# Compressed attention: distances accumulated in PSUM, exponentials reading PSUM, and two jobs moved to VectorE

## The chip, the cores and the metric

The kernel runs as one program on one core of a Trainium2 chip. The core has five engines that run side by side and meet at semaphores: TensorE (PE; its weight loads are listed as PEld), VectorE (DVE), ScalarE (ACT), GpSimd (POOL) and SyncE (SP, which issues transfers). The metric is the device time of one execution in microseconds (us); lower is better.

## The reference, cut to what matters

The program is a two-layer decoder trunk of 1024 positions. The change touches one stage of layer 1, the compressed branch of its sparse attention: 16 heads in 2 groups attend to 63 compressed blocks.

```python
s = jnp.einsum('bghtd,bgcd->bghtc', q, k_cmp).astype(jnp.float32) * NSA_HEAD_DIM ** -0.5
dist = (pos[:, :, None] - pos[:, end_idx][:, None, :]).astype(jnp.float32)
s = s - slopes[None, :, :, None, None] * dist[:, None, None]
s = jnp.where(valid, s, NEG_INF)
m = jnp.max(s, axis=-1, keepdims=True)
p = jnp.where(valid, jnp.exp(s - m), 0.0)
p = p / jnp.maximum(jnp.sum(p, axis=-1, keepdims=True), 1e-20)
o = jnp.einsum('bghtc,bgcd->bghtd', p.astype(v_cmp.dtype), v_cmp)
```

The output `o` is weighted by a gate of each head and position. The probabilities `p`, summed over the heads of a group, choose 8 of 16 blocks for the next branch.

## The kernel before, in words

The stage is the function `compressed`. It stands between the projection of layer 1 and the branch of selected blocks (names `nsaatt_`). It begins and ends with a barrier of all engines, so nothing of another stage runs beside it, apart from two large loads (`near`, `window`) that are issued as it begins and that the following work needs. The heads go in 8 pairs, i = 0 to 7; a pair covers 1024 queries as 8 tiles of 128 rows. `W` is 63, and a head's row of 63 stands in a row of 64. Each engine has its program written out in order, and semaphores join them. For pair i:

- PE `score_pair(i)` makes 8 products, 128 columns each, into `s_ps[i % 2]`, two PSUM banks (L2613). The keys are scaled so that the distance can be added as it is and multiplied by the head's slope later.
- DVE `shift(i)` adds the distances `near_cmp` to the scores, from PSUM into `e` in SBUF (L2688), takes the maximum of each row (L2691) and multiplies it by the slope into `bias` (L2694).
- ACT `exps(i)` makes 16 exponentials of 63 columns in place in `e`, each with its sum (L2653).
- DVE `normalise(i)` masks the first tile (L2701), sums it anew, inverts the sums, makes `weight` (inverse times gate, L2705) and `p` (L2709).
- POOL makes `p_gated`, `e` times `weight` (L2597), and after `p` adds the two heads of the pair into `p_sum` (L2605).
- PE `turn_pair(i)` transposes `p_gated` into `t_ps` (L2623), ACT copies that to `p_cols` (L2674), PE `values(i)` multiplies by the values into `o_ps` (L2632), and ACT `outputs(i)` copies the result to `o_all` (L2659).

`e`, `p`, `p_gated` and `s_ps` have two buffers each. PE runs score 0, score 1, and then for each i score i+2, values i-1, turn i. ACT runs exponentials i+1, outputs i-1, copies i. DVE runs shift i+1, normalise i, and then some work for the choice: after i = 4 `choose(0)` for the first group (L2721 to L2734), after i = 5 and i = 6 two long `leave_out` additions each (L2553), and after i = 7 `add_last` (L2717) and `choose(1)`. The first `shift` waits for `small_here`, the load of `near_cmp` and the slopes.

Of the kernel before, what the change touches and what calls it, by code (L numbers as in the profile page):

```python
# [2557 lines left out]
def compressed(nc, q_cols, k_cmp_pair, v_cmp_pair, near_cmp, seen_cmp, fixed, free, slopes, small_here, near_here, gates, near, chosen,  # L2558
# [6 lines left out]
    PER_GROUP_PAIRS = PAIRS // KV_GROUPS  # L2565
    with Phase(nc, "cmpatt") as ph:
# [19 lines left out]
        with nc.Block() as block:
            @block.gpsimd
            def _(pool):
# [3 lines left out]
                for i in range(PAIRS):  # L2592
                    b, total_of = i % 2, p_sum[:, i // PER_GROUP_PAIRS, :, 1:W + 1]
                    pool.wait_ge(weighted, i + 1)
                    if i >= 2:
                        pool.wait_ge(turned, 2 * (i - 1))
                    pool.tensor_tensor(p_gated[:, b, :, :, 0:W], e[:, b, :, :, 0:W], over(weight[:, b].unsqueeze(3), SHAPE),  # L2597
                                       ALU.mult).then_inc(gated, 1)
# [47 lines left out]
            def _(act):  # L2646
                def exps(i):
                    act.wait_ge(shifted, i + 1)
                    if i >= 2:
# [6 lines left out]
                def outputs(i):  # L2656
                    for half in range(2):
                        act.wait_ge(valued, 2 * i + half + 1)
                        act.activation(o_all[:, i * SEQ + half * BANK:i * SEQ + (half + 1) * BANK], o_ps[half][:, :],  # L2659
                                       ACT.Copy).then_inc(out_ready, 1)  # L2660
# [14 lines left out]
                outputs(PAIRS - 1)  # L2675

            @block.vector
            def _(dve):
# [312 lines left out]
```

## Time and profile before

| what | value |
|---|---|
| time, median of 3 runs | 2247.51 us (2247.35 to 2253.42) |
| time of the profiled execution | 2250.12 us |
| span of the profiled execution | 2248.3 us, 30272 instructions |
| busy in the whole span: PE, DVE, ACT, POOL | 1981.4, 948.3, 698.9, 456.5 us |

The span runs from the first to the last instruction, and the time of the profiled execution is 1.8 us more than it. All places in the trace below are in us from the start of the span. The stage takes the stretch from 1263.4 to 1341.9.

### The profile page before, as it was taken

The numbers are of one execution on the slowest core, as the hardware profiler recorded it, in microseconds if no ns is written. First come the engines' busy times: TensorE is split into PE (matmuls) and PEld (weight loads), VectorE is DVE, ScalarE is ACT, GpSimd is POOL, SyncE is SP. The second block draws the span as 40 slices with busy tenths as digits, with TensorE's granted clock in tenths as the row PEclk, the third lists the DMA queues.
The fourth block names the chain that finished last, engine by engine and source line by source line (L and its number), as shares of the span: only waits on it lengthen the run. The fifth ranks groups of instructions, "written<-read, shape, count | busy, mean of one in ns | idle before, by whom it ended". The sixth has DMA issues, their size and how long they took to land. (4 is left out here: it accounts for less than half of the span.)

```text
span 2248.3 us, 30272 instructions
## 1 busy us (share of the span) xinstructions
PE 1981.4 (88%) x11225; PEld 1261.9 (56%) x11225; DVE 948.3 (42%) x2302; ACT 698.9 (31%) x1761; POOL 456.5 (20%) x617
## 2 busy tenths in 40 slices
PE   6998859999969989859999768999999996999986
PEld 3444426655566756545655435666666555756764
DVE  3896874533252112104223486666664225211111
ACT  4013555531101111112122566666765110111111
POOL 0001003321022212110000255454544002121211
PEclk9999969999979999989999978999999996999999
DMA  5000010121387999836000200001001117799993
GB/s 216 0 0 0 0 47 20 39 88 66 153 362 286 383 348 379 312 88 190 1 0 1 78 1 11 10 11 48 20 11 42 75 66 319 256 381 358 362 339 109
DMA packets 80889, 307.77 MB, mean 137 GB/s; under 512 B 18353, under 2 KB 23496, under 8 KB 63847
## 3 DMA queue, kind: packets, MB, share of 16 engines
q1 hardware_dynamic: 66342, 272.23, 31.2%
q0 software_dynamic: 14400, 33.59, 6.0%
q8 instruction: 92, 1.51, 0.3%
q14 instruction: 55, 0.44, 0.1%
HBM read 276.75 MB, written 47.89 MB: 144 GB/s over the span
## 5 line engine op out<-in xcount | busy, mean ns | idle before, releaser
L1693 PEld LDWEIGHTS experts_gu_ps<-experts_x_cols,moew_w 128*128 128x128 f32 x1920 | 221.1, 195 | 16.4 <-issue 16.4
L1693 PE MATMUL experts_gu_ps<-experts_x_cols,moew_w 128*128 128x128 f32 x1920 | 225.1, 279 | 4.6 <-DVE experts_x_cols L1779 4.6
L1108 POOL TENSOR_SCALAR nsaatt_probs<-nsaatt_probs,nsaatt_inv,trunk_gates_or_logits 128x384 f32<-128x384 f32 (+7 forms) x256 | 185.6, 739 | 201.2 <-DVE nsaatt_inv L1135 201.2
L1826 DVE TENSOR_TENSOR experts_sig<-experts_gu_ps,experts_sig 128x256 f32<-128x256 f32 x50 | 21.2, 425 | 389.3 <-ACT experts_sig L1791 389.3
L1079 ACT ACTIVATE nsaatt_probs<-nsaatt_probs,nsaatt_bias 128x384 f32<-128x384 f32 (+7 forms) x256 | 169.0, 667 | 9.4 <-DVE nsaatt_bias L1130 9.3
L1037 PE MATMUL nsaatt_turn<-trunk_ident,nsaatt_probs 128*128 128x128 f32 x912 | 123.8, 279 | 23.5 <-DVE nsaatt_probs_cols L1001 9.2
L1705 PE MATMUL experts_gu_ps<-moew_w,experts_x_cols 128*64 128x512 f32 x384 | 110.1, 653 | 38.7 <-issue 38.7
L1027 PE MATMUL nsaatt_scores<-layer_k_cols,trunk_x_rows 64*128 64x384 f32 (+3 forms) x640 | 129.9, 517 | 14.4 <-DVE nsaatt_top L1121 13.0
L1791 ACT ACTIVATE experts_sig<-experts_gu_ps 128x256 f32<-128x256 f32 x50 | 19.2, 384 | 382.2 <-PE experts_gu_ps L1693 243.9
L1083 ACT ACTIVATE nsaatt_probs_cols<-nsaatt_turn 128x512 f32<-128x512 f32 (+1 forms) x204 | 96.3, 514 | 117.8 <-PE nsaatt_turn L1037 116.5
L1037 PEld LDWEIGHTS nsaatt_turn<-trunk_ident,nsaatt_probs 128*128 128x128 f32 x912 | 97.3, 141 | 57.4 <-issue 37.8
L1050 PE MATMUL nsaatt_values<-nsaatt_probs_cols,layer_v_rows 128*64 128x128 f32 x1824 | 114.0, 276 | 0.0
L1615 POOL DMA_INDIRECT moe_x<-h_rows,moe_index x50 | 51.6, 1032 | 304.2 <-PE experts_x_ps L1674 284.4
L1050 PEld LDWEIGHTS nsaatt_values<-nsaatt_probs_cols,layer_v_rows 128*64 128x64 f32 x1824 | 98.5, 137 | 25.8 <-issue 20.2
L2187 PE MATMUL nsain_q_ps<-l1b_w_in,l1b_h_cols 128*128 128x512 f32 x256 | 111.7, 594 | 0.0
L1735 PE MATMUL experts_y_ps<-moew_w,experts_hid 128*128 128x512 f32 x240 | 108.1, 593 | 2.0 <-DVE trunk_x_rows L1854 2.0
L268 DVE SCALAR_TENSOR_TENSOR l0a_conv<-layer_v_rows,l0a_taps,l0a_conv 128x1024 f32<-128x1024 f32 x87 | 104.8, 1283 | 0.0
L1705 PEld LDWEIGHTS experts_gu_ps<-moew_w,experts_x_cols 128*64 128x64 f32 x384 | 35.1, 150 | 110.9 <-issue 110.9
L561 DVE TENSOR_TENSOR trunk_x_rows<-out_acc,trunk_x_rows 128x512 f32<-128x512 f32 x32 | 22.1, 692 | 171.8 <-PE out_acc L489 171.8
L1027 PEld LDWEIGHTS nsaatt_scores<-layer_k_cols,trunk_x_rows 64*128 64x128 f32 x640 | 54.3, 192 | 59.3 <-issue 36.2
L1795 ACT ACTIVATE trunk_x_rows<-experts_y_ps,moe_gates 128x512 f32<-128x512 f32 x50 | 34.4, 688 | 149.6 <-PE experts_y_ps L1735 80.7
L2187 PEld LDWEIGHTS nsain_q_ps<-l1b_w_in,l1b_h_cols 128*128 128x128 f32 x256 | 48.2, 190 | 58.0 <-issue 57.9
(416 smaller groups left out, 3497.5 us busy)
## 6 DMA issues: line engine op xcount, KB each, us to landing
moew_w<-in_moe_w_gate_dram SPq DMA_DIRECT2D x54, 1024.0 KB, 12.1
moew_w<-in_moe_w_up_dram SPq DMA_DIRECT2D x54, 1024.0 KB, 17.2
moew_w<-in_moe_w_down_dram SPq DMA_DIRECT2D x54, 1024.0 KB, 25.7
trunk_x_rows<-in_moe_w_gate_dram SPq DMA_DIRECT2D x10, 1024.0 KB
trunk_x_rows<-in_moe_w_up_dram SPq DMA_DIRECT2D x10, 1024.0 KB
trunk_x_rows<-in_moe_w_down_dram SPq DMA_DIRECT2D x10, 1024.0 KB
trunk_x_rows<-in_x_dram SPq DMA_DIRECT2D x16, 512.0 KB, 8.4
h_rows<-out_h_rows SPq DMA_DIRECT2D x16, 512.0 KB, 2.6
```

The source lines that it names most:

```text
L268: ins = dve.scalar_tensor_tensor(out=to, in0=shifted, scalar=w, in1=to, op0=ALU.mult, op1=ALU.add)
L1027: last = pe.matmul(scores_of(s, r, h)[:, lo:hi], st["q"][h], br["k"][h](lo, hi), start=True, stop=True)
L1037: last = pe.transpose(t_ps[n % TURNS][:, (h * (hi - lo) + b - lo) * P:(h * (hi - lo) + b - lo + 1) * P], part(s, r, h)[:, b * P:(b + 1) * ...
L1050: last = pe.matmul(o_ps[h * V_DIM:(h + 1) * V_DIM, 0:P], br["v"][h](b), turned_probs[:, n % PT_BUFS, at:at + P], start=(r == 0 and b == 0) ...
L1079: act.activation(part(s, r, h), part(s, r, h), ACT.Exp, bias=bias[:, b, i:i + 1], scale=steps[s]["scale"][h], accum_out=total[:, b, i:i + ...
L1083: return act.activation(to, source, ACT.Copy)
L1108: pool.tensor_scalar(part(s, r, h), part(s, r, h), inv[:, s % BUFS, i:i + 1], 1.0 if gate is None else gate[h], ALU.mult, ALU.mult).then_i ...
L1615: pool.indirect_dma_start(out=x_rows[:, s, :], out_offset=None, in_=h_dram, in_offset=bass.IndirectOffsetOnAxis(ap=rows.bitcast(U32), axis=0),
L1693: last = pe.matmul(to, wm[:, c, half * P:(half + 1) * P], x_cols[:, b, c, :], start=(c == 0), stop=(c == CHUNKS - 1))
L1705: last = pe.matmul(gu_ps[b][mine, :].rearrange("p (k f) -> p k f", k=2), x_cols[:, b, c, mine], w[s][:, GATE:UP + 1, c * HIDDEN:(c + 1) * ...
L1735: last = pe.matmul(y_ps[half][:, :], hid[:, b, c * P:(c + 1) * P], wm[:, c, half * BANK:(half + 1) * BANK], start=(c == 0), stop=(c == 1))
L2187: last = pe.matmul(to, h_cols[:, c, t * P:(t + 1) * P], w_in[:, c, lo:hi], start=(c == 0), stop=(c == CHUNKS - 1))
```

## The change

The distances no longer come in by an addition of DVE. For each half of a pair's scores, PE first multiplies `near_cmp` by the identity matrix into PSUM, 504 columns with each row of 63 written twice for the two heads, and the four products of queries and keys, now of 2 times 63 columns, are accumulated on it. `s_ps` then holds the shifted scores. DVE takes the maximum from PSUM (`peak` in place of `shift`), and ACT's exponentials read PSUM and write `e`. PE's next use of the buffer now waits for the exponentials instead of DVE's addition. The first product of all waits for `small_here`. DVE makes `p_gated` ahead of `p`, and POOL keeps only the additions into `p_sum`. The copies of the output go from ACT to DVE, behind `normalise(i)`; those of the last pair stand behind `choose(1)`.

```diff
@@ score_pair, PE
+                def add_in_place(i, half, rows, start):
+                    grid = s_ps[i % 2][:, half * BANK:(half + 1) * BANK].rearrange("p (t h w) -> p t h w", t=TILES // 2, h=2)
+                    return pe.matmul(grid[:, :, :, 0:W], ident[:, :], over(rows, (P, TILES // 2, 2, W)), start=start, stop=not start)
+
                 def score_pair(i):
+                    if i == 0:
+                        pe.wait_ge(small_here, 32)
                     if i >= 2:
-                        pe.wait_ge(taken, i - 1)
-                    for t in range(TILES):
-                        last = pe.matmul(s_ps[i % 2][:, t * P:(t + 1) * P], q_cols[:, i * SEQ + t * P:i * SEQ + (t + 1) * P],
-                                         k_cmp_pair[:, i // PER_GROUP_PAIRS].rearrange("p h c -> p (h c)"), start=True, stop=True)
+                        pe.wait_ge(exped, EXPS * (i - 1))
+                    for half in range(2):
+                        add_in_place(i, half, near_cmp[:, 4 * half:4 * half + 4, :].unsqueeze(2), True)
+                        for t in range(4 * half, 4 * half + 4):
+                            last = pe.matmul(s_ps[i % 2][:, t * P:(t + 1) * P].rearrange("p (h w) -> p h w", h=2)[:, :, 0:W],
+                                             q_cols[:, i * SEQ + t * P:i * SEQ + (t + 1) * P],
+                                             k_cmp_pair[:, i // PER_GROUP_PAIRS, :, 0:W], start=False, stop=t % 4 == 3)
                     last.then_inc(scored, 1)
@@ exps, ACT
-                            act.activation(e[:, i % 2, t, h, 0:W], e[:, i % 2, t, h, 0:W], ACT.Exp, scale=SLOPES[2 * i + h],
+                            act.activation(e[:, i % 2, t, h, 0:W], s_ps[i % 2][:, (2 * t + h) * HD:(2 * t + h) * HD + W], ACT.Exp, scale=SLOPES[2 * i + h],
                                            bias=bias[:, i % 2, t, h:h + 1], accum_out=total[:, i % 2, t, h:h + 1]).then_inc(exped, 1)
@@ peak in place of shift, and outputs, DVE
-                    dve.tensor_tensor(rows, s_ps[b][:, :].rearrange("p (t h w) -> p t h w", t=TILES, h=2)[:, :, :, 0:W],
-                                      over(near_cmp[:, :, :].unsqueeze(2), SHAPE), ALU.add).then_inc(taken, 1)
-                    dve.wait_ge(taken, i + 1)
-                    mine.link(dve.tensor_reduce(top[:, :, :], rows, X_AXIS, ALU.max))
+                    mine.link(dve.tensor_reduce(top[:, :, :], s_ps[b][:, :].rearrange("p (t h w) -> p t h w", t=TILES, h=2)[:, :, :, 0:W],
+                                                X_AXIS, ALU.max))
...
+                def outputs(i):
+                    for half in range(2):
+                        dve.wait_ge(valued, 2 * i + half + 1)
+                        dve.tensor_copy(o_all[:, i * SEQ + half * BANK:i * SEQ + (half + 1) * BANK], o_ps[half][:, :]).then_inc(out_ready, 1)
@@ normalise, DVE
                     dve.tensor_tensor(weight[:, b], total[:, b], gates[:, 2 * i:2 * i + 2, 0, :].rearrange("p h t -> p t h"),
                                       ALU.mult).then_inc(weighted, 1)
+                    dve.wait_ge(weighted, i + 1)
+                    if i == 0:
+                        dve.wait_ge(cleared, 2)
+                    if i >= 2:
+                        dve.wait_ge(turned, 2 * (i - 1))
+                    dve.tensor_tensor(p_gated[:, b, :, :, 0:W], rows, over(weight[:, b].unsqueeze(3), SHAPE), ALU.mult).then_inc(gated, 1)
                     if i >= 2:
                         dve.wait_ge(added, 2 * (i - 1))
                     dve.tensor_tensor(p[:, b, :, :, 0:W], rows, over(total[:, b].unsqueeze(3), SHAPE), ALU.mult).then_inc(p_ready, 1)
@@ main loop, DVE
                     normalise(i)
+                    if i:
+                        outputs(i - 1)
                     if i == PER_GROUP_PAIRS:
                         dve.wait_ge(added, 2 * PER_GROUP_PAIRS)
                         choose(0)
...
                 dve.wait_ge(added, 2 * PAIRS)
                 choose(1)
+                outputs(PAIRS - 1)
```

Two places show the order that follows. First PE at the beginning of the stage, in the program before: `cmpatt_s_ps` are the scores (`score_pair`), `cmpatt_t_ps` the transposes, `cmpatt_o_ps` the products with the values; the number behind the x counts the instructions of a row.

```order
L2613 MATMUL cmpatt_s_ps<-layer_o_all,trunk_x_rows 128x128 x24
L2623 MATMUL cmpatt_t_ps<-trunk_ident,cmpatt_p_gated 128x128 x8
L2613 MATMUL cmpatt_s_ps<-layer_o_all,trunk_x_rows 128x128 x8
L2632 MATMUL cmpatt_o_ps<-cmpatt_p_cols,layer_o_all 128x512 x2
L2623 MATMUL cmpatt_t_ps<-trunk_ident,cmpatt_p_gated 128x128 x8
```

The same engine in the changed program, from the scores of pair 2 (`l1d_small` holds `near_cmp`):

```order
L2628 MATMUL cmpatt_t_ps<-trunk_ident,cmpatt_p_gated 128x128 x8
L2607 MATMUL cmpatt_s_ps<-l1d_small,trunk_ident 128x8x63
L2617 MATMUL cmpatt_s_ps<-layer_o_all,trunk_x_rows 128x2x63 x4
L2607 MATMUL cmpatt_s_ps<-l1d_small,trunk_ident 128x8x63
L2617 MATMUL cmpatt_s_ps<-layer_o_all,trunk_x_rows 128x2x63 x4
L2637 MATMUL cmpatt_o_ps<-cmpatt_p_cols,layer_o_all 128x512 x2
L2628 MATMUL cmpatt_t_ps<-trunk_ident,cmpatt_p_gated 128x128 x8
```

Eight products became ten, two of them 504 columns wide, and the order of scores, values and transposes is as it was.

Second, DVE for one pair in the middle of the stage, before: from the addition of one pair's distances to the next pair's.

```order
L2688 TENSOR_TENSOR cmpatt_e<-cmpatt_s_ps,l1d_small 128x16x63
L2691 TENSOR_REDUCE cmpatt_top<-cmpatt_e 128x16
L2694 TENSOR_TENSOR cmpatt_bias<-cmpatt_top,l1c_slopes 128x16
L2701 TENSOR_TENSOR cmpatt_e<-cmpatt_e,l1d_small 128x2x63
L2702 TENSOR_REDUCE cmpatt_total<-cmpatt_e 128x2
L2703 TENSOR_SCALAR cmpatt_total<-cmpatt_total 128x16
L2704 RECIPROCAL cmpatt_total<-cmpatt_total 128x16
L2705 TENSOR_TENSOR cmpatt_weight<-cmpatt_total,trunk_gates_or_logits 128x16
```

`p` (L2709) follows that. In the changed program a pair reads:

```order
L2683 TENSOR_REDUCE cmpatt_top<-cmpatt_s_ps 128x16
L2687 TENSOR_TENSOR cmpatt_bias<-cmpatt_top,l1c_slopes 128x16
L2699 TENSOR_TENSOR cmpatt_e<-cmpatt_e,l1d_small 128x2x63
L2700 TENSOR_REDUCE cmpatt_total<-cmpatt_e 128x2
L2701 TENSOR_SCALAR cmpatt_total<-cmpatt_total 128x16
L2702 RECIPROCAL cmpatt_total<-cmpatt_total 128x16
L2703 TENSOR_TENSOR cmpatt_weight<-cmpatt_total,trunk_gates_or_logits 128x16
L2710 TENSOR_TENSOR cmpatt_p_gated<-cmpatt_e,cmpatt_weight 128x16x63
L2713 TENSOR_TENSOR cmpatt_p<-cmpatt_e,cmpatt_total 128x16x63
L2693 COPY layer_o_all<-cmpatt_o_ps 128x512 x2
```

One long instruction left DVE's list at the head of the pair; three came in behind `weight`, one of them for the next transposes and two for the pair before.

## Rows read from the trace of the kernel before

**Rows 1.** Windows: stretch, length, busy PE, PEld, DVE, ACT, POOL, then PE clock, DMA.
```profile
1269.60:1304.70 35.10, 22.38 (x117) 17.31 (x116) 23.81 (x45) 34.53 (x181) 21.88 (x13) 0.81 0.19 77
1304.70:1312.10 7.40, 5.06 (x30) 3.37 (x28) 7.12 (x32) 6.28 (x31) 4.51 (x3) 1.00 0.01 3
1312.10:1331.10 19.00, 8.15 (x22) 4.30 (x20) 18.47 (x22) 14.12 (x72) 12.01 (x6) 0.64 0.00 0
1331.10:1337.50 6.40, 4.74 (x12) 2.04 (x12) 6.15 (x8) 2.23 (x6) 3.87 (x2) 0.73 0.00 0
1337.50:1341.90 4.40, 3.48 (x4) 0.97 (x4) 4.15 (x30) 1.76 (x4) 0.00 (x0) 0.61 0.00 0
```

**Rows 2.** Timeline of DVE: start, duration, what, idle before and its releaser.
```profile
1266.91 1.21 DVE L2688 TENSOR_TENSOR cmpatt_e<-cmpatt_s_ps,l1d_small 128x1008 f32<-128x1008 f32 x1 [4.41 <-DMA l1c_slopes<-masks]
...
1279.36 1.21 DVE L2688 TENSOR_TENSOR cmpatt_e<-cmpatt_s_ps,l1d_small 128x1008 f32<-128x1008 f32 x1 [1.82 <-POOL cmpatt_p_gated L2597]
...
1281.93 0.28 DVE L2701 TENSOR_TENSOR cmpatt_e<-cmpatt_e,l1d_small 128x126 f32<-128x126 f32 x1
...
1283.16 1.20 DVE L2709 TENSOR_TENSOR cmpatt_p<-cmpatt_e,cmpatt_total 128x1008 f32<-128x1008 f32 x1
```

**Rows 3.** Timeline of ACT: the first exponential, and one pair of the loop.
```profile
1269.61 0.35 ACT L2653 ACTIVATE cmpatt_e<-cmpatt_e,cmpatt_bias 128x63 f32<-128x63 f32 x1 [3.10 <-DVE cmpatt_bias L2694]
...
1282.05 0.35 ACT L2653 ACTIVATE cmpatt_e<-cmpatt_e,cmpatt_bias 128x63 f32<-128x63 f32 x1
...
1287.35 1.05 ACT L2659 ACTIVATE layer_o_all<-cmpatt_o_ps 128x512 f32<-128x512 f32 x2
1288.30 1.06 ACT L2674 ACTIVATE cmpatt_p_cols<-cmpatt_t_ps 128x512 f32<-128x512 f32 x2
1289.26 0.34 ACT L2653 ACTIVATE cmpatt_e<-cmpatt_e,cmpatt_bias 128x63 f32<-128x63 f32 x1
```

**Rows 4.** Timeline of PE: last work ahead of the stage, then products at either clock.
```profile
1261.83 0.66 PE L2222 MATMUL nsain_turn<-trunk_ident,nsain_twice 128*128 128x128 f32 x4 [0.88 <-DVE nsain_twice L2362]
...
1287.08 1.95 PE L2613 MATMUL cmpatt_s_ps<-layer_o_all,trunk_x_rows 128*128 128x128 f32 x16
1288.93 1.98 PE L2632 MATMUL cmpatt_o_ps<-cmpatt_p_cols,layer_o_all 128*128 128x512 f32 x4
...
1299.79 1.09 PE L2623 MATMUL cmpatt_t_ps<-trunk_ident,cmpatt_p_gated 128*128 128x128 f32 x8 [0.59 <-POOL cmpatt_p_gated L2597]
...
1321.67 3.78 PE L2632 MATMUL cmpatt_o_ps<-cmpatt_p_cols,layer_o_all 128*128 128x512 f32 x4 [0.82 <-ACT cmpatt_p_cols L2674]
```

**Rows 5.** Windows: PE's busy time and granted clock around two of its pauses.
```profile
1274.00:1279.30 5.30, 0.00 (x0) 0.00 (x0) 2.30 (x6) 5.30 (x34) 2.73 (x2) 0.50 0.44 185
1279.30:1282.00 2.70, 2.68 (x13) 2.68 (x14) 2.57 (x4) 2.18 (x8) 2.46 (x2) 0.50 0.00 0
1284.00:1290.00 6.00, 5.69 (x33) 3.81 (x32) 3.97 (x10) 6.00 (x31) 4.58 (x3) 1.00 0.00 0
...
1294.00:1296.00 2.00, 2.00 (x11) 2.00 (x10) 1.90 (x5) 2.00 (x8) 1.41 (x2) 0.50 0.01 4
```

**Rows 6.** Timeline: POOL's additions, and DVE's long additions in two places.
```profile
1286.06 2.60 POOL L2605 TENSOR_TENSOR cmpatt_p_sum<-cmpatt_p_sum,cmpatt_p 128x504 f32<-128x504 f32 x2
...
1305.49 1.32 DVE L2722 TENSOR_TENSOR cmpatt_score<-cmpatt_fours,cmpatt_p_sum 128x128 f32<-128x128 f32 x1
...
1317.01 4.56 DVE L2553 TENSOR_TENSOR l1c_chosen<-l1c_near,l1c_left_out 128x1024 f32<-128x1024 f32 x2
...
1362.66 0.54 DVE L2553 TENSOR_TENSOR l1c_chosen<-l1c_near,l1c_left_out 128x384 f32<-128x384 f32 x1
```

**Rows 7.** Groups of instructions by form: prices taken from other stages (busy, mean ns).
```profile
L2272 ACT ACTIVATE nsain_square<-nsain_rows 128x256 f32<-128x256 f32 x8 | 3.3, 418 | 0.0
L2287 ACT ACTIVATE nsain_rows<-nsain_kv_ps 128x256 f32<-128x256 f32 x8 | 3.1, 383 | 28.6 <-PE nsain_kv_ps L2187 28.6
L1001 DVE COPY nsaatt_probs_cols<-nsaatt_turn 128x512 f32<-128x512 f32 x56 | 38.5, 688 | 14.6 <-PE nsaatt_turn L1037 14.1
```

More of the change, by code:

```diff
@@ L2565, in compressed @@
     PER_GROUP_PAIRS = PAIRS // KV_GROUPS
+    EXPS = 2 * TILES
     with Phase(nc, "cmpatt") as ph:
@@ L2581, in compressed @@
         o_ps = [ph.ps(f"o_ps{i}") for i in range(2)]
-        (cleared, scored, taken, own, shifted, exped, weighted, p_ready, gated, added, turned, copied, valued, out_ready) = (
-            ph.sem(n) for n in ("cleared", "scored", "taken", "own", "shifted", "exped", "weighted", "p_ready", "gated",
+        (cleared, scored, own, peaked, exped, weighted, p_ready, gated, added, turned, copied, valued, out_ready) = (
+            ph.sem(n) for n in ("cleared", "scored", "own", "peaked", "exped", "weighted", "p_ready", "gated",
                                 "added", "turned", "copied", "valued", "out_ready"))
@@ L2593, in _ @@
                     b, total_of = i % 2, p_sum[:, i // PER_GROUP_PAIRS, :, 1:W + 1]
[L2594 to L2598, printed above, removed]
                     if i == PAIRS - 1:
@@ L2647, in exps @@
                 def exps(i):
-                    act.wait_ge(shifted, i + 1)
+                    act.wait_ge(peaked, i + 1)
                     if i >= 2:
+                        act.wait_ge(gated, i - 1)
                         act.wait_ge(p_ready, i - 1)
@@ L2652, in exps @@
                         for h in range(2):
-                            act.activation(e[:, i % 2, t, h, 0:W], e[:, i % 2, t, h, 0:W], ACT.Exp, scale=SLOPES[2 * i + h],
+                            act.activation(e[:, i % 2, t, h, 0:W], s_ps[i % 2][:, (2 * t + h) * HD:(2 * t + h) * HD + W], ACT.Exp, scale=SLOPES[2 * i + h],
                                            bias=bias[:, i % 2, t, h:h + 1], accum_out=total[:, i % 2, t, h:h + 1]).then_inc(exped, 1)
[L2656 to L2660, printed above, removed]
                 flat = gates[:, :, :, :].rearrange("p h r t -> p (h r t)")
@@ L2679, in _, with peak @@
                 mine = Own(dve, own)
-                def shift(i):
+                def peak(i):
                     b = i % 2
-                    rows = e[:, b, :, :, 0:W]
                     dve.wait_ge(scored, i + 1)
+                    if i:
+                        dve.wait_ge(peaked, i)
+                    mine.link(dve.tensor_reduce(top[:, :, :], s_ps[b][:, :].rearrange("p (t h w) -> p t h w", t=TILES, h=2)[:, :, :, 0:W],
+                                                X_AXIS, ALU.max))
                     if i >= 2:
-                        dve.wait_ge(gated, i - 1)
-                        dve.wait_ge(p_ready, i - 1)
-                    dve.tensor_tensor(rows, s_ps[b][:, :].rearrange("p (t h w) -> p t h w", t=TILES, h=2)[:, :, :, 0:W],
-                                      over(near_cmp[:, :, :].unsqueeze(2), SHAPE), ALU.add).then_inc(taken, 1)
-                    dve.wait_ge(taken, i + 1)
-                    mine.link(dve.tensor_reduce(top[:, :, :], rows, X_AXIS, ALU.max))
-                    if i >= 2:
-                        dve.wait_ge(exped, 2 * TILES * (i - 1))
-                    dve.tensor_tensor(bias[:, b], top[:, :, :], over(slopes[:, 2 * i:2 * i + 2, 1].unsqueeze(1), (P, TILES, 2)),
-                                      ALU.mult).then_inc(shifted, 1)
+                        dve.wait_ge(exped, EXPS * (i - 1))
+                    dve.tensor_tensor(bias[:, b], top[:, :, :], over(slopes[:, 2 * i:2 * i + 2, 1].unsqueeze(1), (P, TILES, 2)),
+                                      ALU.mult).then_inc(peaked, 1)
+                def outputs(i):
+                    for half in range(2):
+                        dve.wait_ge(valued, 2 * i + half + 1)
+                        dve.tensor_copy(o_all[:, i * SEQ + half * BANK:i * SEQ + (half + 1) * BANK], o_ps[half][:, :]).then_inc(out_ready, 1)
                 def normalise(i):
@@ L2736, in _ @@
                 dve.wait_ge(small_here, 32)
-                shift(0)
+                peak(0)
                 for i in range(PAIRS):
                     if i + 1 < PAIRS:
-                        shift(i + 1)
+                        peak(i + 1)
                     if i == 0:
```

6 lines of the change are left out of this document (2 added, 4 removed).

## The prediction

> **What bounds the kernel now.** I read the windows first. The stage is a chain between two barriers, so a microsecond won or lost in it should reach the end. Read it in four stretches. From the first exponential to the first choice (35.1 us) ACT is busy 34.5 [rows 1]: it is the bound there. In the three stretches behind that, DVE is busy 7.1 of 7.4, 18.5 of 19.0, then 10.3 of 10.8 us [rows 1]: DVE is the bound, and ACT idles.
>
> Next the timelines. ACT's pair takes 7.21 us (1282.05 to 1289.26): 5.30 for sixteen exponentials, 0.95 for the output copies, 0.96 for the copies of the transposes [rows 3]. DVE waits at the head of a pair, 1.82 us, for POOL's gated product [rows 2], since it must not overwrite `e`; but in this stretch DVE runs ahead of ACT's end, so that wait alone is not worth its length.
>
> PE is nobody's bound before: a pair costs it 1.95 for scores, 1.98 for values and 1.09 for transposes at full clock [rows 4]. Its level moves, though: 0.50 (1.2 GHz) at 1274 to 1282 after a pause, 1.00 (2.4 GHz) from 1284 [rows 5]. The same two value products take 1.98 at one level and 3.78 at the other [rows 4].
>
> **The change, part by part.** Against the profiled execution: span 2248.3, time 2250.1.
>
> *Start.* Before, the scores of pairs 0 and 1 were ready when the small load landed at 1266.9, and the first exponential followed at 1269.61, 2.70 us later [rows 2, 3], of which the addition that goes is 1.25. Now PE waits for that load, and only then makes the scores. No row shows an identity product; nearest are the value products, 512 columns at 1.98 for two [rows 4], so two of 504 cost 1.95, and with the eight of before 3.9 at full clock, 7.6 at half (twice 1.95, and 3.72 by the other row). Then the maximum, the bias product and the handover, 2.70 - 1.25 = 1.45. First exponential after 5.35 to 9.05 us in place of 2.70: +2.65 to +6.35. Which end: PE's last work ends at 1262.5 [rows 4], and 4.4 us of pause follow. The clock was down to half in 1294 to 1296 after a pause of two us, and after the restart at 1279.3 it stayed half for at least 2.7 us, at full by 1284 [rows 5]. Four us at half do 2 us worth of work, the other 1.9 run at full: 5.9 us, so **+4.6**.
>
> *Loop up to the choice, before 35.1.* An exponential from PSUM: ACT's 256 columns cost 383 ns from PSUM and 418 from SBUF [rows 7]; 35 ns off 331 makes 16 of them 4.75, none off leaves 5.30. I take the middle, 5.05, since those rows carry no bias operand. ACT's pair becomes 5.05 + 0.96 = 6.0. DVE's becomes 1.23 for the maximum, 0.1 for the bias, 1.31 for the normalising (1281.93 to 1283.16 [rows 2] and a wait on itself), twice 1.15 for the products, and two copies of PSUM at 0.69 [rows 7], about 1.25 when they overlap: 6.2. PE's: 3.9 + 1.98 + 1.09 = 7.0 with its fill counted each time, somewhat less in a stream. There is also a chain over two pairs: end of exponentials i, scores i+2 (3.9), values i-1 (1.98), the second output copy on DVE (0.69), maximum and bias (1.45), exponentials i+2 (5.05): 13.1 or 6.55 a pair. All four lie between 6.0 and 7.0; I take 6.8 against 7.21.
>
> This is where the stall goes: scores i+2 now wait for the end of exponentials i, and values i-1 are queued behind them on PE, the output copies behind those on DVE, and the next maximum behind the copies. At the front that is visible. Exponentials 0 and 1 end at 10.1; scores 2 could begin only at 5.05, transposes 0 end at 10.05, copied at 11.2; exponentials 2 end at 16.25, and 3 and 4 at 23.05 and 29.85. The normalising, products and copies of pair 4 add 6.3 behind the maximum of pair 5: the choice begins at 36.15, **+1.0**. Bounds: exponentials of 4.75 and a pair of 6.3 give -1.0; scores 2 at half clock (+3.7), exponentials of 5.3 and a pair of 7.0 give +5.8.
>
> *First choice, 7.4.* Alone the same list takes 4.4 in the last stretch [rows 1]. The excess is POOL: DVE's additions of two SBUF operands are held while POOL runs; 128 columns at 1305.49 take 1.32 beside it, 384 columns later, with POOL at less, 0.54 [rows 6]. POOL keeps 2.60 of additions a pair [rows 6]; the copies (1.25) and a reduction (0.75) come first now, so some 0.6 remains: 5.0, **-2.4** (bound -3.0).
>
> *Pairs 5 and 6, 19.0.* A pair loses the 1.25 addition and gains 2.4 (gated product, copies). Its two long additions took 4.56 beside POOL [rows 6]; by 0.54 for 384 columns, 1536 columns alone are about 2.0. POOL's two additions begin when `p` is ready; the first hides behind the copies, the second falls between the long additions and holds the second of them 1.3: 3.3. Sum 1.33 + 1.31 + 2.3 + 1.25 + 3.3 = 9.5, twice 19.0: **0** (-2.6 without the hold).
>
> *End, 10.8.* 1.3 + 2.3 + 1.25 (copies 6) + 1.4 (last additions, no longer beside a gated product) + 4.4 + 1.3 (copies of pair 7, behind the choice, where ACT did them alongside): 11.95, **+1.15**.
>
> *Next stage.* PE's last product ends some 5 us ahead of the barrier, so the following scores begin at half clock; estimate from the price difference of one short group, **+0.5** (0 to 1.4).
>
> Sum +4.6 + 1.0 - 2.4 + 0 + 1.15 + 0.5 = +4.85: profiled 2255.0. The median of the runs lies 2.6 below the profiled time, so I forecast 2247.5 + 4.9 = **2252.4**. All low ends give 2.65 - 1.0 - 3.0 - 2.6 + 1.15 = -2.8 (2244.7), all high ends 6.35 + 5.8 - 2.4 + 1.15 + 1.4 = +12.3 (2259.8).
>
> One rule of the Trainium skill speaks against the change. The ten products now write rows of 63 columns with one left out between them, and no row here shows a product that writes so; the sum above takes them at the price of rows without gaps. The page "PSUM — Partial Sum Buffer", section Specifications (TRN2), says that any access pattern with gaps slows matmuls significantly, without a figure. By it the sum could only grow; what a doubling would do stands below as a rival.
>
> **The rivals.**
>
> *PE stays at half clock into the loop* (ends slower, by over 0.3%). Price: each pair whose scores run at half adds 3.7 to the chain that now passes through them. The forecast holds two us of that; two full pairs more make +7.4, 2259.8. For it: the clock fell after only two us of pause, and scores 2 begin after a pause while exponentials 0 run. Against: from pair 2 on PE has 7.0 us of work a pair and hardly a pause; before, 6.0 of 6 busy us held full level [rows 5]. It decides from the second pair at half rate on. 0.18.
>
> *Rows with gaps are slow.* If each of the ten products doubles, PE's pair is 10.9: +3.9 at the start, and 3.9 in each of pairs 2 to 5, +19.5, 2272. Already 40% more would pass 0.3%. Against: the products' own reading in runs is nothing new. 0.07.
>
> *The loop falls to DVE's own 6.2 and POOL holds nothing.* The low ends, -2.8 and a little less where the pair drops below 6.3: 2243 to 2245. For it: the three engines are then balanced. Against: the start cannot be better than +2.65, and it takes a full clock. 0.11.
>
> **How the numbers follow.** Forecast 0.64, rivals 0.18, 0.07, 0.11. Measurement can tell about 0.3%, 6.7 us, from no change. The forecast's own range is 2248 to 2256. Faster by that takes more than all low ends together, so half of the third rival's chance at most: 0.06. Slower: the first two rivals, and a tail of the forecast: 0.28. The rest, 0.66, is the same. The range runs from the low ends to the high ones, 2245 to 2260, and leaves out the slow rows and a bit on either side.
>
> **What would show it.** The changed profile should show PE idle to 1266.9, the first exponential near 1274, identity products near 0.95 each at full clock and the exponentials near 0.30; ACT starts of a pair 6.5 to 7 apart, with waits on PE; DVE without waits for POOL; the first choice near 5 us and begun near 1310; the stage's end near 1346. The prediction is wrong if the products with gaps cost more than the same columns without, if the clock is down for more than the first pair, or if DVE is held by POOL more than I counted.

## The result and the profile after

The changed kernel takes 2252.94 us (median of 22 runs, 2247.22 to 2256.99) against 2248.89 us (22 runs on the same chips): a ratio of 1.0017, 95% interval 1.0011 to 1.0024. That is 3.8 us more (2.5 to 5.4), within the 0.3% that were called "the same". The profiled execution took 2250.27 us with a span of 2248.4, as long as the profiled one of before. So one execution cannot show 4 us out of 2250; stretches of the stage can.

Windows of the changed kernel, the stretches that answer to [rows 1]; columns as there:

```profile
1275.50:1309.90 34.40, 31.37 (x168) 21.28 (x167) 29.62 (x53) 32.55 (x201) 11.15 (x9) 1.00 0.08 30
1309.90:1315.00 5.10, 5.10 (x27) 3.24 (x25) 4.85 (x31) 1.13 (x4) 1.49 (x2) 1.00 0.00 0
1315.00:1333.20 18.20, 9.68 (x25) 4.77 (x24) 17.66 (x26) 11.58 (x68) 6.61 (x4) 0.64 0.00 0
1333.20:1339.50 6.30, 5.16 (x12) 2.41 (x11) 6.03 (x13) 1.20 (x2) 0.00 (x0) 0.50 0.00 0
1339.50:1345.20 5.70, 1.50 (x3) 0.34 (x1) 5.42 (x32) 0.00 (x0) 0.00 (x0) 0.80 0.00 1
```

The loop takes 34.4 us instead of 35.1, the first choice 5.1 instead of 7.4, the two pairs behind it 18.2 instead of 19.0. All three are shorter. What is longer stands ahead of the first line and behind the last.

PE's timeline at the start of the stage, and one pair of the loop, against [rows 4]:

```profile
1268.40 2.05 PE L2607 MATMUL cmpatt_s_ps<-l1d_small,trunk_ident 128*128 128x504 f32 x2 [4.34 <-DMA l1c_slopes<-masks]
1270.24 1.91 PE L2617 MATMUL cmpatt_s_ps<-layer_o_all,trunk_x_rows 128*128 128x126 f32 x8
1271.95 1.12 PE L2607 MATMUL cmpatt_s_ps<-l1d_small,trunk_ident 128*128 128x504 f32 x2
...
1280.38 1.12 PE L2607 MATMUL cmpatt_s_ps<-l1d_small,trunk_ident 128*128 128x504 f32 x2 [2.94 <-ACT cmpatt_e L2659]
...
1291.28 1.02 PE L2607 MATMUL cmpatt_s_ps<-l1d_small,trunk_ident 128*128 128x504 f32 x2
1292.13 1.05 PE L2617 MATMUL cmpatt_s_ps<-layer_o_all,trunk_x_rows 128*128 128x126 f32 x8
...
1294.76 1.88 PE L2637 MATMUL cmpatt_o_ps<-cmpatt_p_cols,layer_o_all 128*128 128x512 f32 x4
1296.48 1.04 PE L2628 MATMUL cmpatt_t_ps<-trunk_ident,cmpatt_p_gated 128*128 128x128 f32 x8
1297.52 1.12 PE L2607 MATMUL cmpatt_s_ps<-l1d_small,trunk_ident 128*128 128x504 f32 x2
```

PE waits for the small load, makes the first half of pair 0 at half clock (2.05 and 1.91; granted clock 0.50 from 1266 to 1272, 1.00 from 1274) and the second at full. (The number behind the x counts records; an identity, score or value product stands as two, a transpose as one.) In the loop durations overlap, so read the starts: an identity product costs 0.85, four score products 0.89, two value products 1.72.

ACT's timeline, the first exponential, that of pair 2, and one pair of the loop, against [rows 3]:

```profile
1275.51 0.31 ACT L2659 ACTIVATE cmpatt_e<-cmpatt_s_ps,cmpatt_bias 128x63 f32<-128x63 f32 x1 [7.43 <-DVE cmpatt_bias L2687]
...
1285.69 0.53 ACT L2659 ACTIVATE cmpatt_e<-cmpatt_s_ps,cmpatt_bias 128x63 f32<-128x63 f32 x1
...
1298.94 0.31 ACT L2659 ACTIVATE cmpatt_e<-cmpatt_s_ps,cmpatt_bias 128x63 f32<-128x63 f32 x1 [0.50 <-DVE cmpatt_bias L2687]
1303.56 1.17 ACT L2672 ACTIVATE cmpatt_p_cols<-cmpatt_t_ps 128x512 f32<-128x512 f32 x2
1305.24 0.31 ACT L2659 ACTIVATE cmpatt_e<-cmpatt_s_ps,cmpatt_bias 128x63 f32<-128x63 f32 x1 [0.50 <-DVE cmpatt_bias L2687]
```

DVE's timeline against [rows 2, 6]: the heads of two pairs, a sum in the first choice, the long additions of pair 5, the last copies:

```profile
1297.32 1.20 DVE L2683 TENSOR_REDUCE cmpatt_top<-cmpatt_s_ps 128x16 f32<-128x1008 f32 x1
...
1303.64 1.20 DVE L2683 TENSOR_REDUCE cmpatt_top<-cmpatt_s_ps 128x16 f32<-128x1008 f32 x1
...
1310.68 1.05 DVE L2726 TENSOR_TENSOR cmpatt_score<-cmpatt_fours,cmpatt_p_sum 128x128 f32<-128x128 f32 x1
...
1321.14 2.96 DVE L2553 TENSOR_TENSOR l1c_chosen<-l1c_near,l1c_left_out 128x1024 f32<-128x1024 f32 x2
...
1343.91 1.29 DVE L2693 COPY layer_o_all<-cmpatt_o_ps 128x512 f32<-128x512 f32 x2
```

Sixteen exponentials take 4.62 us (1298.94 to 1303.56), and ACT, the bound before, now waits 0.5 in every pair, for DVE. DVE does not wait: its pair is 6.3 us of work without a gap, and POOL's gated product, for which it waited 1.82 at the head of a pair, is gone.

All runs in one table. Times are us from the start of POOL's first memset of the stage (1263.39 in the trace before, 1264.96 after) to the starts of: the first exponential, the two choices, DVE's first instruction of the next stage. "Next stage" runs from there to the first product of the output projection (1733.1 before, 1737.2 after); "clock" is PE's granted clock in its first 36 us by the windows view. The last column is the ratio of the times to the kernel before, with its interval. The other columns are of one execution each; those of e2 and e12 are the longest of their runs, that of e11 is the shortest of its.

| run | first exp | choice 1 | choice 2 | stage ends | next stage | clock | ratio |
|---|---|---|---|---|---|---|---|
| before | 6.22 | 41.35 | 74.13 | 79.29 | 390.4 | 0.76 | |
| after | 10.55 | 44.97 | 74.51 | 80.77 | 391.5 | 0.74 | 1.0017 [1.0011, 1.0024] |
| e1 | 7.11 | 42.84 | 72.38 | 78.64 | 392.4 | 0.79 | 0.9998 [0.9990, 1.0007] |
| e2 | 10.52 | 47.53 | 77.07 | 83.33 | 391.4 | 0.72 | 1.0002 [0.9993, 1.0010] |
| e3 | 10.15 | 44.61 | 74.14 | 79.29 | 390.6 | 0.78 | 1.0006 [0.9996, 1.0015] |
| e4 | 12.40 | 54.49 | 83.38 | 89.64 | 391.3 | 0.72 | 1.0049 [1.0034, 1.0063] |
| e5 | 10.21 | 42.58 | 72.85 | 78.01 | 388.6 | 0.86 | 0.9989 [0.9979, 0.9999] |
| e6 | 6.09 | 44.79 | 76.82 | 83.08 | 392.6 | 0.65 | 1.0019 [1.0009, 1.0030] |
| e7 | 7.11 | 41.58 | 71.08 | 77.35 | 392.5 | 0.66 | 1.0002 [0.9992, 1.0012] |
| e8 | 7.11 | 41.53 | 68.36 | 73.53 | 392.1 | 0.81 | 0.9983 [0.9972, 0.9993] |
| e9 | 8.74 | 43.22 | 70.07 | 75.23 | 388.6 | 0.86 | 0.9982 [0.9972, 0.9991] |
| e10 | 10.65 | 45.07 | 71.92 | 78.18 | 392.4 | 0.66 | 1.0003 [0.9992, 1.0014] |
| e11 | 8.81 | 43.13 | 72.70 | 78.96 | 390.6 | 0.78 | 1.0018 [1.0007, 1.0029] |
| e12 | 8.74 | 41.10 | 71.37 | 76.53 | 390.3 | 0.76 | 0.9986 [0.9976, 0.9996] |

In the two profiles the change costs 4.33 to the first exponential; the loop gives back 0.71, what lies between the choices 3.24; from the second choice on it costs 1.10, and the next stage 1.05. Stage +1.48, with the next +2.5: the low end of what the runs show.

### The profile page after: what moved, and what is told of

It is laid out like the page before. It is cut to its first block and busy times, and to the rows that moved or that the text cites. A ratio compares the mean times of both kernels' runs of the same rounds, so it can differ in the third digit from the quotient of the medians.

```text
span 2248.4 us, 30329 instructions
## 1 busy us (share of the span) xinstructions
PE 1993.9 (89%) x11257; PEld 1266.2 (56%) x11257; DVE 950.3 (42%) x2318; ACT 686.5 (31%) x1745; POOL 433.3 (19%) x609
## 5 line engine op out<-in xcount | busy, mean ns | idle before, releaser
L1795 ACT ACTIVATE trunk_x_rows<-experts_y_ps,moe_gates 128x512 f32<-128x512 f32 x50 | 34.4, 688 | 149.6 <-PE experts_y_ps L1735 77.8
```

## The experiments

All start from the changed kernel unless said otherwise.

**e1: products first, for the first two pairs.** A bank is begun by its first score product, and the distances are added last.

```diff
+ for i in range(2):
+     for half in range(2): products(i, half, True)
+ pe.wait_ge(small_here, 32)
+ for i in range(2):
+     distances(i, 0, False)
+     distances(i, 1, False).then_inc(scored, 1)
- score_pair(0)
- score_pair(1)
```

> Pairs 0 and 1 only: the products of q and k go into PSUM before the small load is waited for, and the identity products with the distances are added behind them; all other pairs as in the changed kernel. Theory 'late scores' (the start is longer because PE makes all ten products of a pair behind the load): first exponential about 3.5 us after PE is released, if its clock is full by then (two identity products 2.1, maximum, bias and handover 1.45), about 5.0 if it is at half; so 2 to 3.5 us less than the changed kernel, the stage's end as much earlier. Rival 'the loop takes it up' (a pipeline that starts earlier waits later): the first exponential is earlier, but the first choice begins within 1 us of where it did, counted from the start of the stage.

PE's timeline of e1:

```profile
1263.49 3.81 PE L2611 MATMUL cmpatt_s_ps<-layer_o_all,trunk_x_rows 128*128 128x126 f32 x32 [0.94 <-PEq L2170]
1267.13 3.57 PE L2607 MATMUL cmpatt_s_ps<-l1d_small,trunk_ident 128*128 128x504 f32 x8
1275.43 2.05 PE L2607 MATMUL cmpatt_s_ps<-l1d_small,trunk_ident 128*128 128x504 f32 x2 [4.73 <-ACT cmpatt_e L2671]
1277.27 1.83 PE L2611 MATMUL cmpatt_s_ps<-layer_o_all,trunk_x_rows 128*128 128x126 f32 x8
```

The first exponential is 3.44 us earlier: four fifths of the start's 4.33 are work made behind the load. The choice is only 2.13 earlier, since PE now pauses 4.73 us and scores pair 2 at half clock (2.05, 1.83). Both theories had a part of it. The time is back at that of before.

**e2: sixteen spare products during the wait for the load.**

```diff
  if i == 0:
+     for j in range(16):
+         pe.matmul(t_ps[j // 4 % 2][:, ...], ident, ident, start=True, stop=True)
      pe.wait_ge(small_here, 32)
```

> Sixteen spare products of the identity with itself into the PSUM tile of the transposes, while PE waits for the small load; they change no result. Theory 'clock' (2 us of the start are the half clock after a pause of 4.3 us): identity and score products of pair 0 run at the full-clock durations (1.05 for an identity product, 1.05 for four score products), first exponential 1.5 to 2 us earlier than in the changed kernel. Rival 'half clock whatever was done' (the level after the load is not set by the pause): no change of those durations, and at 16 times about 0.5 us at half clock the spare products end 4 us late.

PE's timeline of e2:

```profile
1270.48 5.44 PE L2612 MATMUL cmpatt_t_ps<-trunk_ident 128*128 128x128 f32 x32 [0.94 <-PEq L2170]
1275.75 1.02 PE L2607 MATMUL cmpatt_s_ps<-l1d_small,trunk_ident 128*128 128x504 f32 x2
1276.61 1.05 PE L2619 MATMUL cmpatt_s_ps<-layer_o_all,trunk_x_rows 128*128 128x126 f32 x8
...
1285.84 2.05 PE L2607 MATMUL cmpatt_s_ps<-l1d_small,trunk_ident 128*128 128x504 f32 x2 [2.96 <-ACT cmpatt_e L2661]
```

The durations came as the clock theory said (1.02 and 1.05), the gain did not: the spare products themselves ran mostly at half clock (5.44 for sixteen) and delayed pair 0 by 1.9, all that the clock gave. Then pair 2 was scored at half, and the loop took 37.0 us in place of 34.4. So in this execution it won nothing. Whether it fails in most is not shown: this one, 2259.0 us, is the longest of eleven (median 2249.5), and the ratio of the runs, 1.0002, lies below the changed kernel's with intervals that do not meet. At the same place of the stage the sixteen first products took 3.81 us in e1 and 5.44 in e9, so the spare products too may run at full clock in other executions.

**e3: the copies of pair 7 by ACT.** Only `outputs(PAIRS - 1)` moves from behind `choose(1)` to ACT's list.

> Only the two output copies of pair 7 go back to ACT, beside the second choice. Theory 'behind the choice' (the end of the stage is DVE's list): the stage ends 1.3 us earlier, right at the end of the second choice. Rival (something else holds the end, the barrier or the values of pair 7): less than 0.5 us.

The stage ends 1.48 earlier; 0.40 of that was there at the first exponential. The 1.08 left is the last copies' price, a little less than the 1.3 expected.

**e4: each identity product twice.**

```diff
+ pe.matmul(grid[:, :, :, 0:W], ident[:, :], ..., start=True, stop=True)
  add_in_place(i, half, near_cmp[...], True)
```

> Each identity product is made twice, the second over the first, so that the result is the same. Theory 'PE bounds the loop' (its records fill 1282 to 1314 us): a pair of the loop takes 2.1 us more than 6.3, and the start 2.1 to 4.2 us more; the stage in all +10 to +15. Theory 'DVE bounds the loop' with PE in slack: a pair at most 1 us more, and the stage +4 to +8, most of it in the start.

PE's timeline of e4, one pair from its value products to the next:

```profile
1293.20 1.88 PE L2640 MATMUL cmpatt_o_ps<-cmpatt_p_cols,layer_o_all 128*128 128x512 f32 x4
1294.92 1.04 PE L2631 MATMUL cmpatt_t_ps<-trunk_ident,cmpatt_p_gated 128*128 128x128 f32 x8
1295.79 1.02 PE L2616 MATMUL cmpatt_s_ps<-l1d_small,trunk_ident 128*128 128x504 f32 x2
...
1300.98 1.88 PE L2640 MATMUL cmpatt_o_ps<-cmpatt_p_cols,layer_o_all 128*128 128x512 f32 x4
```

And DVE's, an output copy:

```profile
1302.04 0.69 DVE L2696 COPY layer_o_all<-cmpatt_o_ps 128x512 f32<-128x512 f32 x1 [1.32 <-PE cmpatt_o_ps L2640]
```

A pair takes 7.78 us, and DVE waits 1.32 for PE in it; the stage is 8.9 longer, between the two theories. Neither number for the pair was right: the second identity product costs 2 x 0.85 in a stream, not 2.1, and a pair grew by 1.49. PE had 0.2 us of slack: its own pair by starts is 3.48 (four pieces, 1291.28 to 1294.76 above), 1.72 for the values and 0.87 for the transposes, 6.07 against DVE's 6.3.

**e11: no identity products.** The distances are left out; the score products start and stop by themselves.

> The changed kernel without the identity products, so the distances are left out of the scores (and the output is not the reference's); the score products still write rows with gaps and still wait as they did. Theory 'PE and DVE both stand at 6.1 to 6.3 a pair in the loop': with PE at 4.4 a pair, DVE alone sets it, at 6.2 to 6.3, and the loop gains less than 0.5 us in all, while the start gains about 2 to 3. Rival 'PE sets the loop': a pair falls to ACT's 5.7 or DVE's own sum, at least 0.3 us each. Rows with gaps: eight score products that write 63 of 64 columns take about what those of the kernel before took, 1.95 for sixteen; if they took much more, the gaps would be what costs.

PE's timeline of e11:

```profile
1295.73 2.05 PE L2616 MATMUL cmpatt_s_ps<-layer_o_all,trunk_x_rows 128*128 128x126 f32 x16 [1.30 <-ACT cmpatt_e L2658]
1297.62 1.89 PE L2636 MATMUL cmpatt_o_ps<-cmpatt_p_cols,layer_o_all 128*128 128x512 f32 x4
...
1302.03 2.05 PE L2616 MATMUL cmpatt_s_ps<-layer_o_all,trunk_x_rows 128*128 128x126 f32 x16 [1.31 <-ACT cmpatt_e L2658]
```

And the heads of two of DVE's pairs in it:

```profile
1295.52 1.20 DVE L2682 TENSOR_REDUCE cmpatt_top<-cmpatt_s_ps 128x16 f32<-128x1008 f32 x1
...
1301.81 1.20 DVE L2682 TENSOR_REDUCE cmpatt_top<-cmpatt_s_ps 128x16 f32<-128x1008 f32 x1
```

PE now waits 1.3 in every pair and the pair is still 6.29; first exponential to choice is 34.32 against 34.42. So DVE's list alone sets the loop. The start gains 1.74, a little under the 2 to 3 expected. The stage is 1.8 us shorter than after's; the time does not show it, though 1.0017 less 0.0008 is just within the interval.

**e5 and e6: one half of the change each.** e5 keeps the distances in PSUM and gives the gated products back to POOL and the copies to ACT. e6 starts from the kernel before and only makes those two moves.

```diff
# e5
+ pool.tensor_tensor(p_gated[...], e[...], over(weight[...], SHAPE), ALU.mult).then_inc(gated, 1)
- dve.tensor_tensor(p_gated[...], rows, over(weight[...], SHAPE), ALU.mult).then_inc(gated, 1)
+ act.activation(o_all[...], o_ps[half][:, :], ACT.Copy).then_inc(out_ready, 1)
- dve.tensor_copy(o_all[...], o_ps[half][:, :]).then_inc(out_ready, 1)
# e6: the same four lines with + and - exchanged, on the kernel before
```

> The changed kernel with the gated product back on POOL and all output copies back on ACT, so that only the distances in PSUM and the exponentials from PSUM stay of the change. Theory 'a sum of terms': start +4.4 as in the changed kernel; ACT's pair is 5.3 + 0.95 + 0.96 less what PSUM saves, about 6.9 where it was 7.21, so about -1.5 up to the first choice; the choice stays at 7.4, since POOL's gated product still holds DVE; DVE loses the 1.2 us addition in each of pairs 5, 6 and 7, -3.6 behind the choice, and has no copies of pair 7 at the end; stage -0.7 against before. Rival 'the gated product is needed on DVE' (POOL's product late, as before, holds the next exponentials): loop as before or longer, stage +2 or more.

> The kernel before with the gated products and the output copies moved to DVE, and nothing else: distances are still added by DVE. Theory 'a sum of terms': no change at the start; DVE's pair becomes 1.21 + 1.2 + 0.1 + 1.3 + 2.3 + 1.25 = 7.4 and bounds the loop, where ACT's 7.2 did: +1; first choice 5 us, -2.4; in pairs 5 and 6 DVE has 1.2 us each more than in the changed kernel, so 20.6 in place of 19.0, +1.6; end +2.4; stage +2 to +3 against before. Rival 'POOL was what held the loop': with POOL's product gone the loop falls below 7.0 a pair and the stage is not longer than before.

ACT's timeline of e5, the output copies of two pairs:

```profile
1298.09 1.34 ACT L2670 ACTIVATE layer_o_all<-cmpatt_o_ps 128x512 f32<-128x512 f32 x2
...
1304.62 1.49 ACT L2670 ACTIVATE layer_o_all<-cmpatt_o_ps 128x512 f32<-128x512 f32 x2
```

And DVE's, in the first choice:

```profile
1309.24 1.32 DVE L2734 TENSOR_TENSOR cmpatt_score<-cmpatt_fours,cmpatt_p_sum 128x128 f32<-128x128 f32 x1
...
1311.88 1.30 DVE L2736 TENSOR_TENSOR cmpatt_score<-cmpatt_score,l1d_small 128x128 f32<-128x128 f32 x1
```

With the distances alone the stage is 1.28 us shorter than before's in spite of the start, and the time is 0.11% shorter (0.01 to 0.21). ACT's pair is 6.53 where it was 7.21, by the 0.68 that sixteen exponentials cost less (4.62 for 5.30), and the loop is 2.76 shorter than before; more than expected, because the exponentials cost less than assumed. From the first choice to the end it is 2.51 shorter, not 3.6: only two of DVE's additions of distances stood there (pairs 6 and 7). The choice is back at 7.3 us, three short operations held for over a microsecond each.

The moves alone make the stage 3.79 longer, more than expected: DVE's pair is 7.34 (by the starts 1295.33 and 1302.67 of its additions) and sets the loop. The 3.56 that the loop lost come apart by DVE's starts: its maximum of pair 5 begins 1.12 later after the first exponential than before (32.58 against 31.46), and from there to the choice it takes 2.45 longer (6.12 against 3.67), since the gated product and the copies now stand there too. So the gain of the change is the distances in PSUM, and the moves spend it: from e5 to the changed kernel the loop is 2.04 longer and the end 1.10, what lies between the choices 0.72 shorter.

**e10: POOL's additions of pairs 4 to 6 left out.**

> The changed kernel without POOL's additions of pairs 4, 5 and 6 to the sums (left out altogether, so the second group's choices are not the reference's). Theory 'POOL holds DVE's additions of two SBUF operands': the two long additions behind pairs 5 and 6 fall from 2.96 to about 2.0 together, the short one of the first choice from 1.05 to 0.4, the stage 2.5 us shorter. Rival 'those additions cost that much by themselves': no change in them.

DVE's timeline of e10, at the places of 1310.68 and 1321.14 above:

```profile
1311.34 0.39 DVE L2729 TENSOR_TENSOR cmpatt_score<-cmpatt_fours,cmpatt_p_sum 128x128 f32<-128x128 f32 x1
...
1321.15 1.94 DVE L2553 TENSOR_TENSOR l1c_chosen<-l1c_near,l1c_left_out 128x1024 f32<-128x1024 f32 x2
```

1.05 became 0.39, 2.96 became 1.94, and the choices lie 26.85 us apart in place of 29.54: -2.7 as expected. POOL's additions hold DVE's. POOL's timeline of the changed kernel, the addition beside the one at 1310.68:

```profile
1310.21 1.26 POOL L2601 TENSOR_TENSOR cmpatt_p_sum<-cmpatt_p_sum,cmpatt_p 128x504 f32<-128x504 f32 x1
```

The page "SBUF — State Buffer" of the Trainium skill, section SBUF: two separate sides, calls the port pair that DVE's operations with two SBUF inputs share with GpSimd an exclusive lock; by that rule an addition waits out POOL's whole instruction. The trace agrees: POOL's addition ends at 1311.47, and DVE's, begun at 1310.68, ends 0.26 behind it, at 1311.73, where alone it takes 0.39.

**e7 and e8: a version that beats both.** e7 is e1 with sixteen spare products between the first two pairs and pair 2. e8 is e7 with the copies of pairs 4 to 7 by ACT.

```diff
  first_pairs()
+ spare(16)
# e8, DVE
- if i:
+ if 0 < i <= 4:
      outputs(i - 1)
# e8, ACT
+ if i - 1 >= 4:
+     outputs(i - 1)
```

> As the run with the products of pairs 0 and 1 first, and sixteen spare products of the identity with itself (into the PSUM tile of the transposes) between them and the scores of pair 2, where PE paused for 4.7 us and came back at half clock. Theory 'each pause is paid once, by the next products': the scores of pair 2 cost 3.5 in place of 5.4, the first choice begins 1.5 to 2 us earlier than in that run, the stage is 3.5 to 4 us shorter than the changed kernel's. Rival 'the loop is set by ACT and DVE there' (PE's half clock in pair 2 is hidden): less than 0.5 us against that run.

> The run before this one, and the output copies of pairs 4 to 7 back on ACT, which has idle time behind the first choice, while those of pairs 0 to 3 stay on DVE. Theory 'behind the first choice DVE is the bound': four pairs of copies of 1.25 less on DVE, so up to 5 us less than the run before this one, and the stage about 8 us shorter than the changed kernel's, 7 shorter than before's; the time 0.3% below before's. Rival 'the copies hide in DVE's waits there, or POOL's additions hold the long additions as much longer': 1.3 to 2.5 us less, that of the last pair and a bit.

e7 gets 1.26 of e1's loss in the loop back (34.47 from the first exponential to the choice), somewhat under the 1.5 to 2 expected; its stage is 3.4 shorter than after's. e8 takes 3.8 more off behind the first choice, short of the 5 at most. DVE's timeline of e8 shows why:

```profile
1327.76 1.22 DVE L2727 TENSOR_TENSOR cmpatt_e<-cmpatt_e,l1d_small 128x126 f32<-128x126 f32 x1
```

Without the copies ahead of them POOL's second addition reaches further: DVE's short product of pair 7 takes 1.22 where it is 0.29 in the changed kernel. The stage is 5.8 us shorter than before's, where 7 were expected. With 2244.57 us, ratio 0.9983 (0.9972 to 0.9993), e8 is below the kernel before, by 0.17% where 0.3% were expected, but by more than its interval.

**e9: nine spare products at the end of e8,** beside the second choice, into `s_ps[0]`.

> The run e8 with nine spare products of the identity with itself behind the values of pair 7, into a PSUM tile of the scores that is free by then, beside the second choice. Theory 'the next stage pays for PE's pause' (in the profiles so far the stage behind takes 388.6 to 392.6 us, and the more the longer its first 35 us are at half clock: 17 us at half in the shortest, 28 and more in the longest): PE starts the next stage at full clock and is at half for less of its first 35 us; that stage 1 to 3 us shorter than in e8 (392.1), this one unchanged. Rival 'the next stage pauses by itself': PE's own waits in its first 30 us take the clock down again whatever was done before; that stage within 0.5 us of e8's.

PE's timeline of e9 at the end of the stage:

```profile
1337.57 2.17 PE L2667 MATMUL cmpatt_s_ps<-trunk_ident 128*128 128x128 f32 x18
1340.18 0.71 PE L1027 MATMUL nsaatt_scores<-layer_k_cols,trunk_x_rows 64*128 64x128 f32 x8 [0.44 <-PEq L2587]
1341.81 1.99 PE L1027 MATMUL nsaatt_scores<-layer_k_cols,trunk_x_rows 64*128 64x512 f32 x8 [0.91 <-DVE nsaatt_top L1121]
```

The second of these groups in e8, and the same in e5:

```profile
1340.43 3.67 PE L1027 MATMUL nsaatt_scores<-layer_k_cols,trunk_x_rows 64*128 64x512 f32 x8 [0.91 <-DVE nsaatt_top L1121]
```

```profile
1345.34 1.99 PE L1027 MATMUL nsaatt_scores<-layer_k_cols,trunk_x_rows 64*128 64x512 f32 x8 [0.91 <-DVE nsaatt_top L1121]
```

The next stage begins at full clock (0.71) and takes 388.6 us where e8's took 392.1. But e8 begins it at full too (0.72) and falls to half only in the second group, and e5, which has no spare products at all, has the 0.71, the 1.99 and the 388.6 of e9. So the gain is there, but that the spare products made it is not shown. This execution's own start was 1.63 slower (first score products at half clock, with the same code there), and the medians do not tell e9 from e8. The expectation's 17 and 28 us at half clock are misread: by the granted clock the first 36 us hold 10 us at half in the shortest of those stages (e5), 25 in the longest (e6, e7); the 17 are those of the kernel before.

**e12: e5 with e7's first pairs.**

> The distances alone, as in e5 (gated products on POOL, all output copies on ACT), with the first two pairs of e7 (products ahead of the load, sixteen spare products behind them). Theory 'the two gains add': first exponential 3.1 us earlier than in e5, the first choice and the end of the stage 2.5 to 3.5 us earlier, so a stage of 74.5 to 75.5 where e5 had 78.0 and e8 73.5; time 0.1% below e5's ratio, at about 0.998. Rival 'POOL's gated product takes it up' (the loop is held by POOL and ACT, which start earlier but wait longer): stage within 1 us of e5's.

The first exponential came 1.47 earlier and the stage 1.48: the gain passes through whole, but this execution too made its first products at half clock, so it is half of what was expected; it is the longest of its twelve runs (2250.9 us, median 2246.6). At 0.9986 it is not told from e5 or e8.

## Why the prediction was right, and where it was not

**Start, +4.6: right.** 4.33 in the profile, for the reason given: scores behind the load (e1), the first 3.6 us of them at half clock (four assumed). The scores took 5.66 from PE's release to the maximum (1268.40 to 1274.06) against 5.9.

**Loop, +1.0: wrong in sign, -0.71.** Two steps failed: the price of the exponentials ("I take the middle, 5.05") and the pair ("All four lie between 6.0 and 7.0; I take 6.8"). Counted from the first exponential, the choice was forecast at 36.15 and came at 34.42. Exponentials 2 were to end at 16.25 and ended at 14.80 (1285.69 and 4.62): 1.45 of the 1.73, and 1.3 of that is three times 5.05 less 4.62. The two pairs behind them took 6.96 and 6.29, 0.35 less than two of 6.8.

A loop runs at the longest of its lists, and PE's 7.0 was no such list: durations were added that overlap, and by starts it is 6.07 (e4). ACT's exponentials dropped to 4.62, below the middle of 5.05 and the lower bound of 4.75. The chain over two pairs, 6.55, was no bound either: e11 takes 1.6 us of products out of it, and the pair stays. Left was DVE's 6.2, measured 6.29, which e11 shows to be the bound. So ACT's wait, forecast on PE, is on DVE (0.50). What was right is the list behind the last maximum, 6.3 forecast and 6.29 measured (1303.64 to 1309.93); before it was 3.67. Up to that maximum the loop is 3.3 shorter than before (28.13 us after the first exponential for 31.46). The bound of 6.2 to 6.3 is the first half of the third rival; its other half, that POOL holds nothing, did not come.

**First choice, -2.4: right.** -2.26, with 0.66 of POOL's hold left (0.6 forecast), taken away in e10 and brought back in e5.

**Pairs 5 and 6, 0: off by 0.8.** A long addition lost 1.0 to POOL, not 1.3, and the additions alone are 1.94, as worked out (2.0).

**End, +1.15: right.** From pair 7's normalising (1331.12 before, 1333.25 after) to DVE's first instruction of the next stage (1342.68, 1345.73) it is 0.92 longer, and e3 gives 1.08 of copies back.

**Next stage, +0.5: within its bounds,** 1.05. PE's pause ahead of it grew as forecast, and its first scores ran at half clock. Before and after:

```profile
1342.47 0.71 PE L1027 MATMUL nsaatt_scores<-layer_k_cols,trunk_x_rows 64*128 64x128 f32 x8 [1.36 <-PEq L2586]
...
1345.52 1.22 PE L1027 MATMUL nsaatt_scores<-layer_k_cols,trunk_x_rows 64*128 64x128 f32 x8 [4.51 <-PEq L2587]
```

But the term was taken too lightly: see the last section.

The sum +4.85 was too high by what the loop and the pairs were mis-sized, and the profiles give +2.5; the runs' +3.8 lies between. That the median came within 0.6 us of the forecast is in part luck: the forecast started from 2247.5, and the kernel before took 2248.9 in the runs beside the changed one, so 3.8 stand against a forecast of 4.9.

**The rivals.** PE's return at half clock did not reach the loop here: pair 2 began at full (1.12 at 1280.38). It is real: in e1 it cost 1.3 us, which e7 gives back, and in e2 the loop is 2.6 longer with pair 2 at half. The argument against it took 6.0 of 6 busy us from [rows 5]; PE's are 5.69, the 6.00 are ACT's. Rows with gaps cost next to nothing: an identity product of 504 columns with gaps is 0.85 by its starts, a value product of 512 without them 0.86 (half of 1.72); eight score products that write 126 columns with a gap take 1.89 to the next start in e11, 1.85 before with 128 [rows 4]. The rule of the Trainium skill's page "PSUM — Partial Sum Buffer", section Specifications (TRN2), that gaps slow matmuls significantly, is not borne out by this trace.

## What to carry to other kernels

A change that joins two halves is worth taking apart: here moving work into PSUM paid, and moving work to the engine that was next in line spent it. For a loop, add each engine's starts, not its durations, and take the longest list, not a middle. What feeds an accumulation late belongs last in it, so that the rest can be made ahead of the wait; and work may sit on different engines early and late in a stage, as the bound moves.

## What the runs showed of the hardware that was not expected

PE's clock after a pause is not set by the pause's length alone: after 2.94 us the changed kernel came back at full (1.12), after 2.96 us e2 came back at half (2.05). With the same code e1 made its first sixteen score products in 3.81 us, and e9 and e12 in 5.44, with the first exponential 1.63 later.

That reaches into the next stage, which no run changed. Windows of e9, the first 36 us of it (granted clock third from the end):

```profile
1340.39:1376.39 36.00, 28.23 (x192) 16.54 (x192) 23.81 (x93) 21.64 (x61) 17.09 (x23) 0.86 0.00 1
```

The same window of e8, and one later:

```profile
1339.01:1375.01 36.00, 28.68 (x182) 16.23 (x180) 22.81 (x92) 20.20 (x57) 15.13 (x21) 0.81 0.00 1
...
1439.01:1489.01 50.00, 45.41 (x427) 32.14 (x426) 31.52 (x118) 32.80 (x90) 23.69 (x32) 0.97 0.04 12
```

At a granted clock of 0.86 in its first 36 us the stage took 388.6 us twice, at 0.65 and 0.66 it took 392.4 to 392.6 three times, and the rest lie between; e1 and e8 are longer than their 0.79 and 0.81 suggest, and in both the clock dips once more a hundred microseconds on. So 4 us of a stage go with the clock of its first pauses, as much as the whole change is worth. That the clock alone makes these 4 us is argued from fourteen executions, as no run changed only it; and whether e9's spare products had a part in its level is open, as e5 has the same 0.86 without them.
